# A smaller ring for gathered rows, earlier weights, and one more weight piece kept in SBUF

### What is the reference?

```python
def peer(xn, w_q, keys1, keys2, u, v):
    q = (xt @ w_q).reshape(T, PEER_HEADS, 2, PEER_HALF)      # w_q: 1024 x 2048, one per layer
    ...
    experts = (e1 * PEER_NKEYS + e2).reshape(T, hk)          # hk = 8 heads * 16 picks
    gates = jax.nn.softmax(sc, axis=-1).reshape(T, hk)
    def block(args):
        xb, eb, gb = args                                    # 128 tokens
        ub = jnp.take(u, eb, axis=0)                         # rows of 1024 f32
        hb = jax.nn.gelu(jnp.einsum('tkd,td->tk', ub, xb), approximate=False)
        vb = jnp.take(v, eb, axis=0)
        return jnp.einsum('tk,tkd->td', gb * hb, vb)
```

### Which lines change?

Four things are changed. The v ring has four rows (`RING_V`). The v gather, the diagonal and the weighted row follow the u gather, the dot and the step by 16, 17 and 19 picks instead of 18, 19 and 21. The reciprocal of a head's softmax sum is taken at its pick 14, and its weights are made directly behind its pick 15, before the next head's first dot, where they came behind that head's second dot. The SBUF of the two freed rows (1 MB) holds a third half chunk of `peer_w_q`, which is then loaded once per layer.

```diff
-RING_V = 6
+RING_V = 4
...
-LAG_V, LAG_DIAG, LAG_SUM = 18, 19, 21
+LAG_V, LAG_DIAG, LAG_SUM = 16, 17, 19
...
-KEPT = (("q", 3, 1), ("q", 3, 0),)
+KEPT = (("q", 3, 1), ("q", 3, 0), ("q", 2, 1))
...
         stt = part(NCH, SEQ)
+        kept_place.append(part(HALF))
         kept_place.append(part(HALF))
...
                 for n in range(STAGES * PICKS):
                     u, k = divmod(n, TOPK)
+                    if k == 0 and u:
+                        weight(u - 1)
                     dot(n)
-                    if k == 0 and u:
-                        share(u - 1)
-                    if k == 1 and u:
-                        weight(u - 1)
+                    if k == TOPK - 2:
+                        share(u)
...
-                share(heads - 1)
                 weight(heads - 1)
```

### Where does the old version spend its time?

How to read it: one execution, slowest core, us unless ns; L and a number is a source line. 1 busy time by engine, 2 the same in 40 slices (tenths; PEclk the granted TensorE clock), 3 DMA queues, 4 the chain that set the end, 5 groups by cost and what they waited for, 6 DMA issues and landing times.

```text
span 3120.2 us, 32793 instructions
## 1 busy us (share of the span) xinstructions
PE 2843.5 (91%) x11360; PEld 1704.7 (55%) x11360; DVE 1898.2 (61%) x4102; ACT 860.9 (28%) x2130; POOL 1263.4 (40%) x1159
## 2 busy tenths in 40 slices
PE   8789888898888998968878998999999999999998
PEld 4334333343333443423323677998676775986675
DVE  4586756767557676646653335665675774763674
ACT  3232212232222222212211232222342442221342
POOL 1387776877757777666773002332000000000000
PEclk9899999999999999989999999999999999999999
DMA  7899999999999999999997547565553652445551
GB/s 218 312 375 399 406 405 406 393 405 405 394 403 389 403 406 390 404 390 409 409 409 262 172 126 165 143 171 152 180 202 108 229 203 102 151 142 174 170 202 68
DMA packets 434112, 878.01 MB, mean 281 GB/s; under 512 B 54347, under 2 KB 218987, under 8 KB 433820
## 3 DMA queue, kind: packets, MB, share of 16 engines
q0 software_dynamic: 150112, 547.27, 44.7%
q1 hardware_dynamic: 280752, 328.32, 32.2%
q10 hardware_dynamic: 3084, 0.31, 0.1%
HBM read 874.66 MB, written 1.16 MB: 281 GB/s over the span
## 4 chain that ended last, share of the span: by engine, by line
PE 55%; DMA 17%; POOL 13%; DVE 7%; issue 6%; ACT 2%; SPq 1%; POOLq 0%; DVEq 0%; ACTq 0%
PE pb L1405 12%; DMA arena<-in_peer_v,arena 12%; PE pb L1307 8%; POOL arena L3966 6%; PE pb L1768 6%; POOL arena L3953 5%; PE pb L1487 5%; PE pb L799 5%; PE pb L1641 5%; DMA arena<-in_peer_u,arena 4%; PE pb L1457 2%; PE pb L1638 2%; PE pb L708 2%; ACT arena L3631 1%; PE pb L1321 1%
## 5 line engine op out<-in xcount | busy, mean ns | idle before, releaser
L1307 PE MATMUL pb<-arena,hT 128*128 128x512 f32 x2016 | 974.7, 618 | 182.5 <-DMA arena<-in_peer_v,arena 156.5
L1307 PEld LDWEIGHTS pb<-arena,hT 128*128 128x128 f32 x2016 | 369.9, 195 | 709.9 <-issue 631.4
L2472 DVE CUSTOM_DVE_ANT_0 arena<-arena,xn 128x1024 f32<-128x1024 f32 x410 | 504.1, 1237 | 338.7 <-DMA arena<-in_peer_u,arena 337.9
L3966 POOL DMA_INDIRECT arena<-in_peer_v,arena x512 | 566.1, 1106 | 221.1 <-issue 130.4
L3953 POOL DMA_INDIRECT arena<-in_peer_u,arena x512 | 541.6, 1058 | 204.8 <-issue 141.5
L3876 POOL TENSOR_TENSOR st<-st,mhalf 128x1 f32<-128x1 f32 (+1 forms) x46 | 36.0, 784 | 1206.7 <-DVE st L1978 897.7
L799 PE MATMUL pb<-arena,hT 128*128 128x512 f32 x752 | 346.7, 604 | 16.4 <-DVE cells L1898 7.6
L1405 PE MATMUL pb<-arena 128*128 128x256 f32 x1280 | 285.1, 380 | 4.5 <-ACT arena L3597 3.3
L1405 PEld LDWEIGHTS pb<-arena 128*128 128x128 f32 x1280 | 243.0, 190 | 41.7 <-issue 9.2
L799 PEld LDWEIGHTS pb<-arena,hT 128*128 128x128 f32 x752 | 141.9, 194 | 188.8 <-issue 165.2
L1405 PE MATMUL pb<-arena,hT 128*128 128x256 f32 x960 | 221.4, 382 | 2.1 <-ACT hT L3192 2.1
(11 more groups left out here) (420 smaller groups left out, 3592.9 us busy)
## 6 DMA issues: line engine op xcount, KB each, us to landing
arena<-in_w_in SPq DMA_DIRECT2D x48, 1024.0 KB
arena<-in_ffn_w_gate SPq DMA_DIRECT2D x44, 1024.0 KB, 5.4
arena<-in_ffn_w_up SPq DMA_DIRECT2D x44, 1024.0 KB, 8.1
arena<-in_ffn_w_down SPq DMA_DIRECT2D x44, 1024.0 KB, 10.1
arena<-in_attn_w_in SPq DMA_DIRECT2D x72, 512.0 KB, 6.8
arena<-in_ret_w_in SPq DMA_DIRECT2D x16, 2048.0 KB, 8.1
arena<-in_peer_w_q SPq DMA_DIRECT2D x28, 1024.0 KB, 16.9
arena<-in_w_out SPq DMA_DIRECT2D x16, 1024.0 KB
```

What stands on the lines that cost most here:

```text
L1307: ins = nc.tensor.matmul(pb[:, 2 * t + half, :], diag[:, n % DIAGS, :], vrow[:, n % RING_V, half * CH:(half + 1) * CH], start=n % PICKS == ...
L2472: V.tensor_tensor_reduce(out=row, in0=row, in1=xn[:, n // PICKS % NT, :] if n < first else pflat[:, 0:D], scale=1.0, scalar=0.0, op0=ALU.m ...
L3966: G.indirect_dma_start(out=vrow[:, n % RING_V, :], out_offset=None, in_=table_v, in_offset=bass.IndirectOffsetOnAxis(ap=eid[:, u % 4, k:k ...
```

### How fast was the old version?

| what | value |
|---|---|
| time, median of 3 runs | 3122.26 us (3120.58 to 3123.07) |
| the profiled execution's own time | 3122.01 us |
| its span | 3120.2 us |
| PE busy | 2843.5 us (91%) |
| DVE busy | 1898.2 us (61%) |
| POOL busy | 1263.4 us (40%) |
| ACT busy | 860.9 us (28%) |
| moved by DMA | 878.01 MB, 281 GB/s on average |
| loads of `peer_w_q` | 28 of 1024 KB |

### What happened to the run time?

Run time went up by 2.7%.

The kernel after takes 3201.98 us (median of 4 runs, 3198.32 to 3212.11), the kernel before beside it 3122.66 us: a ratio of 1.0266, 95% interval 1.0251 to 1.0281. That is 79 us slower, where no change was forecast.

The account below looks back on a forecast made before the run. The prediction took DMA bandwidth to bound the first block. Its terms, -5.2 us for two loads fewer, +1.5 for the v ring and +2.6 at the end, sum to -1.1 us: 3121 us, no change, range 3111 to 3138 us.

Parts of the forecast that it names:

- 5.2 us saved: First block: two of 28 peer_w_q loads go, 2.10 MB at 401 GB/s, 5.2 us less, all on the path.
- about 1.5 us lost in the ring: First block, v ring of four rows: 1 to 2 us lost where PE's mixer work comes in lumps.
- 2.6 us lost at the end: After the last dot: twelve v rows left to issue instead of ten, 1.3 us apart, about 2.6 us more.
- the loop just closes: V ring: landing about 10.0 us and PE work 1.96 us fit in four steps of about 3.2 us, 12.8 us.
- VectorE's wait for the Gelu: Weights behind the last dot: VectorE waits 31 times, but has 404 us idle there, so it costs nothing.
- The named way to slower: V ring: PE lump holds three rows, GpSimd stops, DMA runs empty 2% of 1250 us; about 3142 us; slower: chance 0.30.

Follow-up runs that it names:

- the new order alone: The kernel before with weights directly behind a head's last dot and v gather, diagonal, weighted row at 16, 17, 19 picks; v ring six: 3125.34 us, ratio 1.0011.

### Why was the prediction wrong?

The forecast was 3121 us, no change, as the sum of 5.2 us saved, about 1.5 us lost in the ring and 2.6 us lost at the end. The measured time is 3202 us.

**The main cause is the v ring of four rows.** With nothing but the ring cut from six rows to four the kernel before takes 3203.1 us, as long as the whole change; with everything changed but the ring and the kept half chunk it takes 3125.3 us (ratio 1.0011). With five rows it takes 3149.8 us.

**How it costs.** GpSimd issues all gathers, and it has little time to spare. From 400 to 1600 us of the traces (what the profile calls "issue", idle time of mostly 0.3 us in which it sees nothing waited for, is counted as GpSimd's own pauses; GpSimd's busy times are rough):

| kernel | busy, us | its own pauses, us | all waits, us | gathers of each kind | occupied and waiting, us a pick |
|---|---|---|---|---|---|
| before | 874.0 | 208.7 | 117.0 | 394 | 2.75 + 0.30 |
| v ring of 5 | 869.6 | 198.8 | 131.6 | 388 | 2.75 + 0.34 |
| v ring of 4 | 837.3 | 183.8 | 179.0 | 371 | 2.75 + 0.48 |
| after | 842.5 | 190.5 | 164.8 | 371 | 2.78 + 0.44 |

Two gathers a pick take GpSimd 2.75 us of the 3.05 us that a pick lasted before. With fewer v rows the waits grow, and the lost time can hardly be made up. In the kernel after 146.2 of the 164.8 us are waits for PE to have used a v row, against 72.1 of 117.0 before.

A ring row goes round: issue, landing, use by PE, and only then the next issue into it. GpSimd issues in order, so that a v gather that waits for a used row also holds back the u gather behind it. The number of gathers in flight, which feeds the 16 DMA engines, falls. Estimated from the traces (the two median landing times, times the gathers of each kind in 1200 us, over 1200 us), and set beside the bytes moved in the same stretch, 400 to 1600 us:

| kernel | u, v landing, us | gathers of each kind | in flight, estimated | GB/s | time, us |
|---|---|---|---|---|---|
| v ring of 7, one kept half fewer | 12.3, 12.4 | 394 | 8.1 | 403 | 3123.5 |
| before | 10.7, 10.6 | 394 | 7.0 | 401 | 3122.7 |
| v ring of 5 | 8.9, 9.0 | 388 | 5.8 | 395 | 3149.8 |
| u ring of 4 | 8.0, 8.2 | 378 | 5.1 | 386 | 3180.9 |
| v ring of 4, half a row's PE work | 7.9, 7.8 | 375 | 4.9 | 383 | 3188.4 |
| after | 7.9, 7.6 | 371 | 4.8 | 380 | 3202.0 |
| after, v gathers two picks later | 7.4, 7.3 | 369 | 4.5 | 377 | 3204.2 |

Flat from 8.1 to 7.0, the rate falls below that, whichever change made the number small. The number is worked out from the same gathers as most of the rate, so the two columns are not independent; what stands by itself is that each row taken away from the six shortened the landing and lowered the rate. That the short line is the cause of the lower rate, and not only its companion, is argued here: with the four weight loads left out, 520 to 640 us had a shorter line and a lower rate with the pace of the gathers unchanged. GpSimd's wait for used v rows, 90.7 us in the kernel before, is 201.7 us after.

One stall in the kernel after, in order of time (start us, length us; in brackets idle time before and what ended it; the last line is the rate in slices of 3 us from 500 us on):

```profile
511.69 0.94 POOL L3966 DMA_INDIRECT arena<-in_peer_v,arena  x1 [2.68 <-PE pb L1308]
512.93 0.94 POOL L3953 DMA_INDIRECT arena<-in_peer_u,arena  x1 [0.30 <-issue]
518.75 1.36 POOL L3966 DMA_INDIRECT arena<-in_peer_v,arena  x1 [4.88 <-PE pb L1308]
...
513.05 3.71 PE L800 MATMUL pb<-arena,hT 128*128 128x512 f32 x8 [0.75 <-ACT arena L3266]
516.60 5.32 PE L1308 MATMUL pb<-arena,hT 128*128 128x512 f32 x12
...
GB/s 406 397 404 408 408 373 56 253 336 363 392 408 400 373 362 370 359 328 371 400 371 351 381 343 389 391 366 396 373 359 393 388 374 352 258 270 307 386 370 328
```

PE does eight matmuls of the mixer or the query projection (L800) between two rows, no v row is released, GpSimd stands for 4.88 us with the u gather behind the v gather, and from 518 to 521 us the DMA engines move 56 GB/s. For the next 100 us the line is not filled again: from 540 to 580 us GpSimd waits for PE only 1.5 us in all and issues without any other wait, and yet 369 GB/s are moved. The kernel before moves at least 322 GB/s in every slice of 500 to 620 us.

How much of a row's round is due to PE's own work stays open: with half of that work left out 15 us came back, but PE's clock fell too, and it lost only 0.41 us a pick.

The Trainium skill, page "DMA: Bandwidth & Descriptors", section "Anatomy of one DMA — SWDGE (gpsimd) path", gives a transfer issued by GpSimd a fixed part of about 2.0 us beside its bytes at 436 GB/s; by that a lone 512 KB gather would take an estimated 3.2 us. No run here shows a lone gather; the shortest landing of a v row in the kernel before is 4.6 us, and its median is 10.6 us.

**The step that failed: "the loop just closes", with 1 to 2 us lost.** The prediction set 10.0 us of landing and 1.96 us of PE work against four steps of 3.2 us. The 3.2 us were too long as well, since its 1640 us count from the start and the first gather goes out at 118 us; the kernel before has 3.05 us a pick from 400 to 1600 us. Above all it left out the other time of a row's round: six rows at 3.05 us a pick are 18.3 us a round, of which 10.6 us are landing, so about 7.7 us are spent between landing and the next issue (the row waits for its turn on PE, then for GpSimd). Part of that is waiting that a smaller ring can squeeze, part is not. Four rows at the old pace would be 12.2 us a round. With all of the 7.7 us kept, 4.5 us would be left for the landing, less than the shortest landing of a v row in the kernel before (4.6 us). What the kernel after found is a slower round: 4 times 3.23 is 12.9 us, 7.6 us of them landing and 5.3 us the rest. At the old pace these two do not fit either: 12.9 us against 12.2. The term in the sum was 1.5 us; the ring of four alone cost 80 us.

**That the 5.2 us of two loads fewer are all on the path was wrong.** DMA engines busy all the time at 401 GB/s were taken for the pace. With four loads of 1 MB left out of the kernel before, twice what the change saves, the time stayed the same (3122.5 us, ratio 0.9999, interval 0.9989 to 1.0009), and the gathers kept their pace. In the stretch where bytes were missing, 520 to 640 us, GpSimd had no time left: in the kernel before it is busy 96.1 of these 120 us, and 24.1 us are its 80 pauses of 0.3 us. The prediction did not add up what GpSimd is occupied with. That the whole stage is held by GpSimd's issuing is not shown; the stretches with many weight loads move over 400 GB/s, and there the DMA engines may hold it.

**The 2.6 us more at the end were about right for the ring, but their counterpart was missing.** From the last u gather to the start of the next block are 50.4 us before and 49.9 us after. With the ring of four alone they are 54.2 us (1717.6 to 1771.75), 3.8 us more; with the new order and a ring of six 47.9 us (1650.7 to 1698.59), 2.5 us less. The two cancel. Each number is from a single trace.

**That VectorE's wait for the Gelu costs next to nothing was right:** the new order alone is at 1.0011 (1.0000 to 1.0021).

**The named way to slower was the right mechanism, mis-sized:** the prediction's strongest way to slower was that a lump of PE's work holds landed rows, GpSimd stops in order, and DMA runs empty for 2% of the stage, about 3142 us. The stall at 513 to 521 us shows just that. But it was given as the less likely case, and its cost was too small: behind this stall, from 520 to 620 us, only 323 to 377 GB/s are moved in each 20 us. Over 400 to 1600 us the rate is 5.2% lower (380 against 401 GB/s), and 5.2% of the 1500 us or so that the gathers run is about 79 us.

### What carries over to other kernels?

Before a ring that feeds a saturated DMA is cut, take the whole round of a row, ring size times the pace, and subtract the landing time: a good part of what is left (5.3 of 7.7 us here) is needed with a smaller ring too, and the remainder must cover the landing. Add up what the issuing engine is occupied with per step, its pauses between issues included: when that is close to the step (2.75 of 3.05 us here), a stall is not made up again. A busy DMA does not prove that fewer bytes bring time; look whether the gathers that end last would be issued earlier. Here rows in the ring were worth more than saved weight loads up to six rows; the seventh made the landing longer and the kernel no faster.

### What did the runs show of the hardware?

The landing time of a gather depends above all on what else is in line: with v rings of four, five, six and seven rows the median for a v row is 7.6 (in the kernel after), 9.0, 10.6 and 12.4 us, for the same 512 KB, and within the kernel after it is 6.3 us from 500 to 620 us, with 1.11 MB of weight loads, and 11.7 us from 880 to 960 us, with 9.44 MB. GpSimd issues an indirect gather in 0.945 us (median; up to 2.8) and pauses about 0.3 us before the next, so a pair took it 2.75 us on average with the rest of its work; its "busy" of 73% in a window is nearly full. The DMA share of the profile hardly tells a fed queue from a hungry one: 1.02 at 401 GB/s and 0.99 to 1.00 at 380 GB/s. And leaving out half of PE's work on each row brought the granted clock of the stage from 0.97 to 0.78 of full speed, a mean between its levels of 2.4 and 1.2 GHz, so that PE's busy time per pick fell by 0.41 us and not by 0.98 us.
